# Hyena's input units in a diffusion backbone: products of 512 columns on one set of four banks, with copies on ScalarE and adds on VectorE

## The chip, the cores and the metric

The kernel runs on one core of a Trainium2 chip. Its time is what the device takes for one execution, in microseconds (us), the median of several executions. A profiled execution of the same program gives the trace that is read below.

## The reference

A backbone with two layers works on 256 latent tokens with 2048 channels and a context of 256 tokens. Layer 0 mixes tokens by attention and a short gated convolution, layer 1 by Hyena, and each layer then has an MLP. The change is in Hyena's input projection:

```python
def hyena_mixer(h, w_in, conv_w, conv_b, filt, skip):
    p = depthwise_conv(h @ w_in, conv_w) + conv_b
    x0, x1, v = jnp.split(p, 3, axis=-1)
    return x0 * bidir_long_conv(x1 * v, filt, skip)
```

`h` is 256 x 2048 and `w_in` 2048 x 6144. `bidir_long_conv` goes to frequencies, multiplies with the filter's spectrum, and goes back.

## The kernel before

Weights and activations are float32. Each is split into a high part (a rounding to the format fp32r, in which TensorE multiplies) and a low part (what the rounding left). A product is then high weight by high activation, plus high weight by low activation, plus low weight by high activation.

**Units.** All large products are cut in units of 512 output columns, numbered `u` through the kernel. A unit has four quarters `kg` of 512 input rows each. For each quarter SyncE loads 1 MB of weights (`unit`, line 415), ScalarE rounds it (`hi`, writes `w_hi`, counts `hi_done`; line 1411 for everything on ScalarE), VectorE subtracts (`lo`, line 891, writes `w_lo`, counts `lo_done`), and TensorE multiplies. `w_hi` and `w_lo` have two buffers each, so ScalarE rounds a quarter when TensorE has done the high products of the quarter two before it.

**Products.** The activations lie as `act_a[128, 16, 512]`: for each of 16 chunks of channels, 256 columns of high parts and then 256 columns of low parts, one column for a token. There are two forms:

- `gemm` (line 522): per weight tile two products of 256 columns (`a` is 0 or `T`), both into the same 256 columns of a bank of the accumulators (PSUM), and one with the low weights. The four banks `acc` hold the unit's four blocks `ft` of 128 channels. VectorE takes each block out with a copy (`sums`, `fetch`, line 931) into `summed`, and counts `psum_free`.
- `gemm_wide` (lines 579 and 605): per weight tile one product of 512 columns, whose two halves fill a bank, and one of 256 with the low weights into the first half. Units alternate between `acc` and `aux`. At the end ScalarE copies the second halves of all four banks into `summed` (`low_halves`, counts `low_copied`), and VectorE adds the first halves (`all_sums`, line 951).

Hyena's units use `gemm`, as `aux` is taken by its transforms there.

**Hyena's rounds.** There are four rounds `j`, each over 512 channels with three units: n0 (x1), n1 (v) and n2 (x0), that is, twelve units. On TensorE: n0, in whose middle the inverse transform of the round before stands (`inverse`, line 835, rounds 1 to 3; the one of round 3 stands in the next product, `U_ODOUT`); n1; n2 with a transposition in its middle (`turn`); then the forward transform (line 856). Round 0 opens with products in another order (`opening`), and is written out before the loop over rounds 1 to 3.

**Orders.** Nothing schedules: every engine runs its own instructions in the order written. On VectorE (`body`) a unit is: subtraction of its third quarter, a tile of modulation, subtraction of the fourth, a tile, subtraction of the next unit's first quarter, a tile, the copies (`fetched`), subtraction of the next unit's second quarter, then the unit's own work (`post`, the convolution, lines 1229 and 1234). After n2 comes the product with the filter's spectrum (`product`, lines 1351 to 1360), whose second half waits for a load from `k_freq` that ScalarE issues when the forward transform is done. On ScalarE (`body`) it is: rounding of the third quarter, of the fourth, of the next unit's first and of its second. Modulation (line 899) multiplies 0.5 MB tiles of weights with a vector; SyncE loads them (line 404) into two buffers between the weight loads, waits for VectorE to have used an earlier tile, and holds the loads behind it in the meantime.

Of the kernel before, what the change touches and what calls it, by code (L numbers as in the profile page):

```python
# [156 lines left out]
def bass_dit_kernel(nc, x_in, ctx_in, vec_in, tab_in, fwd_in, rope_in, inv_in, small_in, fw3_in, decay_in,  # L157
                    mod_first, mod_rest, ffn_w1, ffn_w2, ev_w_in, ev_w_out, od_w_in, od_w_out, out):
    stack = ExitStack()
    with stack:  # L160
# [349 lines left out]
        def _(pe):  # L510
            def gemm(u, rhs, ready=None, with_ctx=False, mid=None, first=False, opening=False, closing=False, banks=acc):
# [16 lines left out]
                for kg in range(4):  # L528
# [42 lines left out]
                    if kg == 1 and mid:  # L571
                        mid()

            def gemm_wide(u, rhs, ready, banks, opening=False):


                def high(kg, ft, kc):
                    k = 4 * kg + kc
                    return pe.matmul(banks[:, ft, :], w_hi[:, kg % 2, kc * 512 + ft * P:kc * 512 + ft * P + P], rhs[:, k, :],  # L579
                                     start=(k == 0), stop=False)  # L580

                s, base, per = ready or (None, 0, 0)
                for kg in range(4):
                    pe.wait_ge(hi_done, u * 4 + (kg + 1))
                    if opening:
                        for kc in range(4):
                            pe.wait_ge(s, base + 4 * kg + kc + 1)
                            for ft in range(4):
                                if kg == 0 and kc == 0:
                                    pe.wait_ge(psum_free, u * 4 + (ft - 7))  # L590
                                mm = high(kg, ft, kc)
                    else:
                        if ready is not None:
                            pe.wait_ge(s, base + per * 4 * (kg + 1))
                        for ft in range(4):
                            if kg == 0:
                                pe.wait_ge(psum_free, u * 4 + (ft - 7))
                            for kc in range(4):
                                mm = high(kg, ft, kc)
                    mm.then_inc(hi_used, 1)  # L600
                    pe.wait_ge(lo_done, u * 4 + (kg + 1))
                    for ft in range(4):
                        for kc in range(4):
                            k = 4 * kg + kc
                            mm = pe.matmul(banks[:, ft, 0:T], w_lo[:, kg % 2, kc * 512 + ft * P:kc * 512 + ft * P + P],  # L605
                                           rhs[:, k, 0:T], start=False, stop=(k == 15))
                        if kg == 3:
                            mm.then_inc(psum_full, 1)
                    if kg < 3:
                        mm.then_inc(ws_free, 1)  # L610
# [235 lines left out]
                    mm.then_inc(ut_full, 1)  # L846

            def hyena(j, first=False):
                for n in range(3):
                    gemm(j * 3 + (U_D + n), act_a, (normed, 48, 1),  # L850
                         mid=(None if first else (lambda: inverse(j - 1)), None, lambda: turn(j))[n],
                         opening=first and n == 0)
                pe.wait_ge(ut_ready, j * 2 + 2)
                for r in range(4):
                    for tt in range(2):
                        mm = pe.matmul(aux[r][:, :], fwd[:, tt, r * P:r * P + P], uT[:, tt, :],
                                       start=(tt == 0), stop=(tt == 1))
                    mm.then_inc(u_full, 1)
# [20 lines left out]
        def _(dve):  # L879
# [64 lines left out]
            def sums(u):  # L944
                for ft in range(4):
                    fetch(u, ft, center(ft))

            def all_sums(u, banks, low):

# [327 lines left out]

            def mlp_mods(q, u, layer, f0, mu, count, first_gate, xu, step, closing=False):

                low0 = 132 * layer + LOW_F0  # L1280


                for n in range(8):
                    if n == 4:
                        clear_squares(step)
                    v, tiles = u + n, share(n, 8, count)
                    gate = 80 + 96 * layer
                    if n == 7 and closing:
                        body(v, lambda: closing_residual(v, 3, gate, xu + 3, step + 13, aux), None, mu, tiles, closing=True)
                    elif n >= 4:  # L1290
                        body(v, lambda: all_sums(v, BANKS[n % 2], q * 32 + low0 + n * 4 + 4),
                             lambda: wide_residual(v, n - 4, gate, xu + (n - 4), step + (n * 4 - 15), first_gate + n - 3),
                             mu, tiles)
                    else:
                        body(v, lambda: all_sums(v, BANKS[n % 2], q * 32 + low0 + n * 4 + 4), lambda: hidden(v, n, q * 16 + f0 + n * 4), mu, tiles)

            def mlp(q, u, layer, f0, xu, step, final=False):

                low = q * 32 + 132 + LOW_F0

                for m in range(4):
                    body(u + m, lambda: all_sums(u + m, BANKS[m % 2], low + m * 4 + 4), lambda: hidden(u + m, m, q * 16 + f0 + m * 4))
                clear_squares(step)
                gate = 80 + 96 * layer
                for m in range(3 if final else 4):
                    body(u + m + 4, lambda: all_sums(u + m + 4, BANKS[m % 2], low + m * 4 + 20),
                         lambda: wide_residual(u + m + 4, m, gate, xu + m, step + m * 4 + 1))
                if final:
                    body(u + 7, lambda: closing_residual(u + 7, 3, gate, xu + 3, step + 13, aux), last=True)
# [62 lines left out]

            def hyena(j, first=False):
                for n, post in enumerate((x1_in, v_in, x0_in)):
                    body(j * 3 + (U_D + n), lambda: sums(j * 3 + (U_D + n)), lambda: post(j),
                         j + MU_D, share(n, 3, 1), slots=NARROW,
                         mid=None if n or first else (lambda: convolved(j - 1)))
                product(j)
# [6 lines left out]
            body(U_ODOUT, lambda: residual(U_ODOUT, 0, gate), lambda: x_squares(20, 120), mid=lambda: convolved(3))  # L1385
            for m in range(1, 3):
                v = m + U_ODOUT
                body(v, lambda: all_sums(v, BANKS[m % 2], m * 4 + LOW_F0 + 124),
                     lambda: wide_residual(v, m, gate, m + 20, m * 4 + 120))
            body(U_ODOUT + 3, lambda: closing_residual(U_ODOUT + 3, 3, gate, 23, 132, aux), closing=True)  # L1390
            dve.wait_ge(mv_ready, MU_F1)
# [15 lines left out]
        def _(act):  # L1407
# [15 lines left out]
                act.wait_ge(psum_full, u * 4 + 4)  # L1423
                f(summed[:, :, 1:T + 1], banks[:, :, T:2 * T], ACT.Copy).then_inc(low_copied, 4)

            def body(u, evac=None, mid=None, late_mid=None, last=False, closing=False, banks=None):
                hi(u, 2)
                if mid:
                    mid()
# [2 lines left out]
                    late_mid()  # L1432
                if not last:
                    hi(u + 1, 0)
                    if banks is not None:
                        low_halves(u, banks)
                    if not closing:
# [210 lines left out]
            def hyena(j, first=False):  # L1648
                for n in range(3):
                    body(j * 3 + (U_D + n), mid=None if n or first else (lambda: y_high(j - 1)),  # L1650
                         late_mid=(lambda: turned(j)) if n == 2 else None)
                act.dma_start(kf[:, :, :], k_dram[ds(j, 1), :, 0:4:2, :].rearrange("o p r c -> (o p) r c"))\
                    .then_inc(k_landed[0], 16)
                act.wait_ge(u_full, j * 4 + 4)
# [108 lines left out]
```

## Time and profile before

| | us |
|---|---|
| time, median of 3 runs | 2461.82 |
| lowest and highest run | 2459.9 and 2462.75 |
| the profiled execution: span from first to last instruction | 2461.7 |
| Hyena's rounds on TensorE (start of n0 in round 0 to start of `U_ODOUT`) | 1286.08 to 1624.98 |

The page gives no other time of the profiled execution than its span. In a timeline a row is a run of like instructions: start, time from the first one's start to the last one's end, engine, line, operation and tiles, and in brackets how long the engine was idle before it and what ended that. A matmul's start is exact and its end modelled, so the time of a run of products is read from start to start. An engine's instructions overlap a little at their ends.

### The profile page before, as it was taken

How to read it: one execution, taken by the hardware profiler on the slowest of the kernel's cores; microseconds unless marked ns; L12 is line 12 of the kernel's file. 1: busy time of each engine (PE TensorE's matmuls, PEld its weight loads, DVE VectorE, ACT ScalarE, POOL GpSimd, SP SyncE). 2: the span in 40 equal slices, each digit the busy share in tenths (PEclk: the TensorE clock that was granted, in tenths of full speed). 3: DMA queues.
4: the chain of work that ended last, by engine and by line, in shares of the span. 5: the costliest groups of instructions: out<-in, count | busy, mean ns of one | idle time of the engine just before them, and what ended most of it. 6: DMA issues, size and time to landing. Idle time of an engine off the chain costs nothing. (4 is left out here: it accounts for less than half of the span.)

```text
span 2461.7 us, 37186 instructions
## 1 busy us (share of the span) xinstructions
PE 2365.8 (96%) x14336; PEld 2055.0 (83%) x14336; DVE 1827.1 (74%) x2432; ACT 1020.7 (41%) x968; POOL 0.2 (0%) x4
## 2 busy tenths in 40 slices
PE   5989799998999999999989999999899999999998
PEld 2369478887888888888889989999788888888887
DVE  3557769998888888888888777775878655665565
ACT  3532334444444444444443233234444444444444
POOL 0000000000000000000000000000000000000000
PEclk7799899999999999999999999999999999999999
DMA  9887178896888888888875566555677555555552
GB/s 345 303 320 280 48 277 325 334 341 252 307 290 312 314 305 306 298 313 316 300 256 189 206 222 216 201 190 203 231 282 268 185 189 204 187 174 194 199 187 104
DMA packets 266041, 613.80 MB, mean 249 GB/s; under 512 B 12208, under 2 KB 12336, under 8 KB 265456
## 3 DMA queue, kind: packets, MB, share of 16 engines
q1 hardware_dynamic: 260992, 602.08, 68.6%
q10 hardware_dynamic: 4912, 9.77, 1.1%
q8 instruction: 102, 1.67, 0.3%
q14 instruction: 35, 0.29, 0.0%
HBM read 605.51 MB, written 6.29 MB: 249 GB/s over the span
## 5 line engine op out<-in xcount | busy, mean ns | idle before, releaser
L891 DVE TENSOR_TENSOR w_lo<-w_raw,w_hi 128x2048 fp32r<-128x2048 f32 x372 | 849.1, 2289 | 252.7 <-ACT w_hi L1411 237.9
L1411 ACT ACTIVATE w_hi<-w_raw 128x2048 fp32r<-128x2048 f32 x372 | 709.7, 1912 | 572.2 <-PE acc L522 187.8
L579 PE MATMUL acc<-act_a,w_hi 128*128 128x512 f32 x1216 | 293.9, 394 | 8.1 <-issue 4.5
L579 PE MATMUL aux<-act_a,w_hi 128*128 128x512 f32 x1216 | 290.1, 391 | 0.0
L579 PE MATMUL acc<-act_b,w_hi 128*128 128x512 f32 x1216 | 290.1, 391 | 0.0
L579 PEld LDWEIGHTS acc<-act_a,w_hi 128*128 128x128 f32 x1216 | 225.8, 190 | 54.5 <-issue 5.8
L522 PE MATMUL acc<-act_a,w_hi 128*128 128x256 f32 x1920 | 262.6, 287 | 7.3 <-DVE summed L931 4.3
L579 PEld LDWEIGHTS acc<-act_b,w_hi 128*128 128x128 f32 x1216 | 223.5, 188 | 43.2
L579 PEld LDWEIGHTS aux<-act_a,w_hi 128*128 128x128 f32 x1216 | 223.4, 188 | 43.3
L522 PEld LDWEIGHTS acc<-act_a,w_hi 128*128 128x128 f32 x1920 | 248.4, 195 | 10.8 <-issue 4.5
L579 PE MATMUL aux<-act_b,w_hi 128*128 128x512 f32 x1024 | 244.3, 391 | 0.0
L899 DVE SCALAR_TENSOR_TENSOR m_raw<-m_raw,wide 128x1024 f32<-128x1024 f32 x180 | 217.5, 1217 | 5.0 <-DMA m_raw<-mod_rest 4.8
L579 PEld LDWEIGHTS aux<-act_b,w_hi 128*128 128x128 f32 x1024 | 188.2, 188 | 36.4
L899 DVE SCALAR_TENSOR_TENSOR scr<-scr,wide 128x1024 f32<-128x1024 f32 x140 | 169.0, 1218 | 0.0
L605 PEld LDWEIGHTS acc<-act_a,w_lo 128*128 128x128 f32 x1216 | 155.9, 191 | 5.9
L605 PEld LDWEIGHTS aux<-act_a,w_lo 128*128 128x128 f32 x1216 | 155.9, 191 | 5.9
L605 PEld LDWEIGHTS acc<-act_b,w_lo 128*128 128x128 f32 x1216 | 155.9, 191 | 5.9
L605 PE MATMUL acc<-act_b,w_lo 128*128 128x256 f32 x1216 | 157.7, 283 | 0.0
L605 PE MATMUL aux<-act_a,w_lo 128*128 128x256 f32 x1216 | 157.7, 283 | 0.0
L605 PE MATMUL acc<-act_a,w_lo 128*128 128x256 f32 x1216 | 157.7, 283 | 0.0
L605 PEld LDWEIGHTS aux<-act_b,w_lo 128*128 128x128 f32 x1024 | 131.3, 191 | 5.0
L605 PE MATMUL aux<-act_b,w_lo 128*128 128x256 f32 x1024 | 132.8, 283 | 0.0
(163 smaller groups left out, 1986.1 us busy)
## 6 DMA issues: line engine op xcount, KB each, us to landing
w_raw<-ffn_w SPq DMA_DIRECT2D x256, 1024.0 KB, 7.2
m_raw<-mod_rest SPq DMA_DIRECT2D x180, 512.0 KB, 6.5
scr<-mod_rest SPq DMA_DIRECT2D x140, 512.0 KB, 7.0
w_raw<-od_w_in SPq DMA_DIRECT2D x48, 1024.0 KB, 8.1
w_raw<-ev_w_in SPq DMA_DIRECT2D x36, 1024.0 KB, 9.2
w_raw<-mod_first SPq DMA_DIRECT2D x32, 1024.0 KB, 8.8
w_raw<-ev_w_out SPq DMA_DIRECT2D x16, 1024.0 KB, 9.7
w_raw<-od_w_out SPq DMA_DIRECT2D x16, 1024.0 KB, 5.2
```

Of the source, the lines that this page charges most:

```text
L522: return pe.matmul(banks[ft][:, 0:T], w, rhs[:, k, a:a + T], start=start, stop=stop)
L579: return pe.matmul(banks[:, ft, :], w_hi[:, kg % 2, kc * 512 + ft * P:kc * 512 + ft * P + P], rhs[:, k, :], start=(k == 0), stop=False)
L605: mm = pe.matmul(banks[:, ft, 0:T], w_lo[:, kg % 2, kc * 512 + ft * P:kc * 512 + ft * P + P], rhs[:, k, 0:T], start=False, stop=(k == 15))
L891: TT(w_lo[:, kg % 2, :], w_raw[:, kg, :], w_hi[:, kg % 2, :].bitcast(F32), ALU.subtract)\
L899: STT(out=raw, in0=raw, scalar=1.0, in1=wide[:, i % 2 * 1024:i % 2 * 1024 + 1024], op0=ALU.mult, op1=ALU.mult, accum_out=m_part[:, i:i + 1 ...
L1411: return act.activation(out_, in_, func, **kw)
```

## The change

A third form, `gemm_single`, makes products of 512 columns as `gemm_wide` does, but on `acc` alone for every unit. It takes the place of `gemm` in eleven of Hyena's twelve units; n0 of round 0 stays. The emptying goes bank by bank: ScalarE copies the second half of each bank when that bank is full (`single_halves`), and VectorE adds the first half to it (`single_sums`) and frees the bank. ScalarE's copies stand between the rounding of the next unit's first and second quarter. The constants 132 to 176, 124 to 168 and so on only follow the count of `low_copied`, which Hyena now raises too.

```diff
+            def gemm_single(u, rhs, ready, mid=None):
+                s, base, per = ready
+                for kg in range(4):
+                    pe.wait_ge(hi_done, u * 4 + (kg + 1))
+                    pe.wait_ge(s, base + per * 4 * (kg + 1))
+                    for ft in range(4):
+                        if kg == 0:
+                            pe.wait_ge(psum_free, u * 4 + (ft - 3))
+                        for kc in range(4):
+                            k = 4 * kg + kc
+                            mm = pe.matmul(acc4[:, ft, :], w_hi[:, kg % 2, kc * 512 + ft * P:kc * 512 + ft * P + P], rhs[:, k, :],
+                                           start=(k == 0), stop=False)
+                    mm.then_inc(hi_used, 1)
+                    pe.wait_ge(lo_done, u * 4 + (kg + 1))
+                    for ft in range(4):
+                        for kc in range(4):
+                            k = 4 * kg + kc
+                            mm = pe.matmul(acc4[:, ft, 0:T], w_lo[:, kg % 2, kc * 512 + ft * P:kc * 512 + ft * P + P],
+                                           rhs[:, k, 0:T], start=False, stop=(k == 15))
+                        if kg == 3:
+                            mm.then_inc(psum_full, 1)
...
             def hyena(j, first=False):
-                for n in range(3):
-                    gemm(j * 3 + (U_D + n), act_a, (normed, 48, 1),
-                         mid=(None if first else (lambda: inverse(j - 1)), None, lambda: turn(j))[n],
-                         opening=first and n == 0)
+                if first:
+                    gemm(U_D, act_a, (normed, 48, 1), opening=True)
+                for n in range(1 if first else 0, 3):
+                    gemm_single(j * 3 + (U_D + n), act_a, (normed, 48, 1), mid=(lambda: inverse(j - 1), None, lambda: turn(j))[n])
...
+            def single_sums(u, low):
+                for ft in range(4):
+                    dve.wait_ge(low_copied, low + (ft + 1))
+                    TT(center(ft), acc[ft][:, 0:T], center(ft), ALU.add).then_inc(psum_free, 1)
...
-                    body(j * 3 + (U_D + n), lambda: sums(j * 3 + (U_D + n)), lambda: post(j),
+                    body(j * 3 + (U_D + n), lambda: sums(U_D) if first and n == 0 else single_sums(j * 3 + (U_D + n), j * 12 + (n * 4 + 156)), lambda: post(j),
...
+            def single_halves(u):
+                for ft in range(4):
+                    act.wait_ge(psum_full, u * 4 + (ft + 1))
+                    f(summed[:, ft, 1:T + 1], acc[ft][:, T:2 * T], ACT.Copy).then_inc(low_copied, 1)
...
                     hi(u + 1, 0)
+                    if single:
+                        single_halves(u)
                     if banks is not None:
                         low_halves(u, banks)
                     if not closing:
                         hi(u + 1, 1)
```

On ScalarE, in the loop over rounds 1 to 3, from the rounding of n0's fourth quarter to that of n1's third (`hi_used`, `lo_done`: TensorE's high products and VectorE's subtraction of the quarter two before; `landed`: the load; ISA and REGISTER_ALU rows only prepare a wait). Before:

```order
L1417 REGISTER_ALU [waits landed3]
L1411 ACTIVATE w_hi<-w_raw 128x2048 [waits lo_done,hi_used]
L1415 ISA
L1417 ISA [waits landed0]
L1411 ACTIVATE w_hi<-w_raw 128x2048 [waits lo_done,hi_used]
L1411 ACTIVATE w_hi<-w_raw 128x2048 [waits lo_done,hi_used,landed1]
L1417 REGISTER_ALU [waits landed2]
L1411 ACTIVATE w_hi<-w_raw 128x2048 [waits lo_done,hi_used]
```

and now (line 1411 has become 1444):

```order
L1450 REGISTER_ALU [waits landed3]
L1444 ACTIVATE w_hi<-w_raw 128x2048 [waits lo_done,hi_used]
L1448 ISA
L1450 ISA [waits landed0]
L1444 ACTIVATE w_hi<-w_raw 128x2048 [waits lo_done,hi_used]
L1444 ACTIVATE summed<-acc 128x256 [waits psum_full] x2
L1462 REGISTER_ALU
L1444 ACTIVATE summed<-acc 128x256 [waits psum_full]
L1462 REGISTER_ALU
L1444 ACTIVATE summed<-acc 128x256 [waits psum_full]
L1444 ACTIVATE w_hi<-w_raw 128x2048 [waits lo_done,hi_used,landed1]
```

Four copies that wait for full banks of n0 have come in ahead of the rounding of n1's second quarter (the one that waits for `landed1`).

On VectorE, in round 0, from the subtraction of n1's fourth quarter to n1's own work, where `low_copied` counts ScalarE's copies. Before:

```order
L891 TENSOR_TENSOR w_lo<-w_raw,w_hi 128x2048 [waits ws_free,hi_done]
L899 SCALAR_TENSOR_TENSOR m_raw,m_part<-m_raw,wide 128x1024 [waits m_landed0]
L931 COPY summed<-acc 128x256 [waits psum_full] x4
L891 TENSOR_TENSOR w_lo<-w_raw,w_hi 128x2048 [waits psum_full,hi_done]
L1229 TENSOR_SCALAR worked<-summed,vec 128x256 [waits psum_free]
```

and now:

```order
L919 TENSOR_TENSOR w_lo<-w_raw,w_hi 128x2048 [waits ws_free,hi_done]
L927 SCALAR_TENSOR_TENSOR m_raw,m_part<-m_raw,wide 128x1024 [waits m_landed0]
L979 TENSOR_TENSOR summed<-acc,summed 128x256 [waits low_copied] x4
L919 TENSOR_TENSOR w_lo<-w_raw,w_hi 128x2048 [waits psum_full,hi_done]
L1262 TENSOR_SCALAR worked<-summed,vec 128x256 [waits psum_free]
```

The four copies became four adds that wait for ScalarE instead of TensorE; the subtraction behind them waits for the same rounding as before (`hi_done`), and no row has changed its place.

## Rows read from the trace of the kernel before

**Rows 1.** The head of the profile's page.

```profile
span 2461.7 us, 37186 instructions
...
PE 2365.8 (96%) x14336; PEld 2055.0 (83%) x14336; DVE 1827.1 (74%) x2432; ACT 1020.7 (41%) x968; POOL 0.2 (0%) x4
```

**Rows 2.** Timeline of TensorE: two quarters in a Hyena unit, two in a wide unit.

```profile
1397.08 4.00 PE L522 MATMUL acc<-act_a,w_hi 128*128 128x256 f32 x32
...
1402.84 4.00 PE L522 MATMUL acc<-act_a,w_hi 128*128 128x256 f32 x32
...
1209.08 3.82 PE L579 MATMUL aux<-act_b,w_hi 128*128 128x512 f32 x16
...
1214.65 3.82 PE L579 MATMUL aux<-act_b,w_hi 128*128 128x512 f32 x16
```

**Rows 3.** Waits from 1280 to 1630 us: who, for whom, total, times, longest.

```profile
PE acc L522 <- DVE summed L931: 4.3, 4, 1.8
```

**Rows 4.** Timelines of VectorE (DVE), SyncE (SPq) and ScalarE (ACT), round 2, n1.

```profile
1481.70 1.45 DVE L931 COPY summed<-acc 128x256 f32<-128x256 f32 x4
...
1483.07 2.28 DVE L891 TENSOR_TENSOR w_lo<-w_raw,w_hi 128x2048 fp32r<-128x2048 f32 x1
...
1491.94 1.22 DVE L899 SCALAR_TENSOR_TENSOR m_raw<-m_raw,wide 128x1024 f32<-128x1024 f32 x1
...
1493.97 1.73 SPq L415 DMA_DIRECT2D w_raw<-od_w_in  x3
...
1501.66 1.92 ACT L1411 ACTIVATE w_hi<-w_raw 128x2048 fp32r<-128x2048 f32 x1 [7.42 <-DMA w_raw<-od_w_in]
...
1507.05 1.41 DVE L931 COPY summed<-acc 128x256 f32<-128x256 f32 x4
```

**Rows 5.** Timeline of VectorE: second half of the frequency product, rounds 0, 1 and 2.

```profile
1374.82 0.69 DVE L1351 TENSOR_TENSOR scr<-aux,scr 128x512 f32<-128x512 f32 x1 [0.47 <-DMA scr<-k_freq]
...
1460.28 0.68 DVE L1351 TENSOR_TENSOR scr<-aux,scr 128x512 f32<-128x512 f32 x1
...
1547.95 0.69 DVE L1351 TENSOR_TENSOR scr<-aux,scr 128x512 f32<-128x512 f32 x1 [1.53 <-DMA scr<-k_freq]
```

**Rows 6.** Timelines of ScalarE and VectorE after the end of a wide unit.

```profile
1209.34 1.03 ACT L1411 ACTIVATE summed<-acc 128x1024 f32<-128x1024 f32 x1 [5.58 <-PE acc L605]
...
1210.26 1.91 ACT L1411 ACTIVATE w_hi<-w_raw 128x2048 fp32r<-128x2048 f32 x1
...
1212.20 2.29 DVE L891 TENSOR_TENSOR w_lo<-w_raw,w_hi 128x2048 fp32r<-128x2048 f32 x1 [0.51 <-ACT w_hi L1411]
```

**Rows 7.** Groups of ScalarE by line and shape: busy us, mean ns, idle before.

```profile
L1411 ACT ACTIVATE rstd<-acc 128x256 f32<-128x256 f32 x5 | 1.9, 383 | 12.4 <-PE acc L622 12.4
```

**Rows 8.** Timelines of TensorE and VectorE where n1 follows n0, rounds 1 to 3.

```profile
1482.53 4.00 PE L522 MATMUL acc<-act_a,w_hi 128*128 128x256 f32 x32
...
1570.21 4.00 PE L522 MATMUL acc<-act_a,w_hi 128*128 128x256 f32 x32
...
1397.80 2.28 DVE L891 TENSOR_TENSOR w_lo<-w_raw,w_hi 128x2048 fp32r<-128x2048 f32 x1
...
1570.76 2.28 DVE L891 TENSOR_TENSOR w_lo<-w_raw,w_hi 128x2048 fp32r<-128x2048 f32 x1
```

**Rows 9.** Timeline of VectorE: four instructions of 128 x 256 with two tensors.

```profile
1472.24 1.42 DVE L1370 TENSOR_TENSOR worked<-summed,scr 128x256 f32<-128x256 f32 x4
```

**Rows 10.** Timeline of TensorE: n2 begins in rounds 2 and 3.

```profile
1507.53 5.59 PE L522 MATMUL acc<-act_a,w_hi 128*128 128x256 f32 x32 [1.80 <-DVE summed L931]
...
1594.51 4.10 PE L522 MATMUL acc<-act_a,w_hi 128*128 128x256 f32 x32 [1.10 <-DVE summed L931]
```

**Rows 11.** Windows: stretch, length, busy time of PE, PEld, DVE, ACT, POOL; PEclk; DMA share; GB/s.

```profile
1507.50:1513.00 5.50, 5.47 (x33) 5.47 (x34) 5.50 (x11) 0.00 (x0) 0.00 (x0) 0.69 0.79 277
```

**Rows 12.** Timeline of TensorE: the last inverse transform, after round 3.

```profile
1636.89 7.07 PE L835 MATMUL aux<-late,scr 128*128 128x256 f32 x32
```

More of the change, by code:

```diff
@@ L572, in gemm @@
                         mid()
+            def gemm_single(u, rhs, ready, mid=None):
[19 more added lines that the diff above has]
+                            mm.then_inc(psum_full, 1)
+                    if kg < 3:
+                        mm.then_inc(ws_free, 1)
+                    if kg == 1 and mid:
+                        mid()
             def gemm_wide(u, rhs, ready, banks, opening=False):
@@ L1278, in mlp_mods @@
             def mlp_mods(q, u, layer, f0, mu, count, first_gate, xu, step, closing=False):
-                low0 = 132 * layer + LOW_F0
+                low0 = 176 * layer + LOW_F0
                 for n in range(8):
@@ L1297, in mlp @@
             def mlp(q, u, layer, f0, xu, step, final=False):
-                low = q * 32 + 132 + LOW_F0
+                low = q * 32 + 176 + LOW_F0
                 for m in range(4):
@@ L1387, in _ @@
                 v = m + U_ODOUT
-                body(v, lambda: all_sums(v, BANKS[m % 2], m * 4 + LOW_F0 + 124),
+                body(v, lambda: all_sums(v, BANKS[m % 2], m * 4 + LOW_F0 + 168),
                      lambda: wide_residual(v, m, gate, m + 20, m * 4 + 120))
@@ L1424, in low_halves, with body @@
                 f(summed[:, :, 1:T + 1], banks[:, :, T:2 * T], ACT.Copy).then_inc(low_copied, 4)
-            def body(u, evac=None, mid=None, late_mid=None, last=False, closing=False, banks=None):
+            def single_halves(u):
+                for ft in range(4):
+                    act.wait_ge(psum_full, u * 4 + (ft + 1))
+                    f(summed[:, ft, 1:T + 1], acc[ft][:, T:2 * T], ACT.Copy).then_inc(low_copied, 1)
+            def body(u, evac=None, mid=None, late_mid=None, last=False, closing=False, single=False, banks=None):
                 hi(u, 2)
@@ L1650, in hyena @@
                     body(j * 3 + (U_D + n), mid=None if n or first else (lambda: y_high(j - 1)),
-                         late_mid=(lambda: turned(j)) if n == 2 else None)
+                         late_mid=(lambda: turned(j)) if n == 2 else None, single=not first or n > 0)
                 act.dma_start(kf[:, :, :], k_dram[ds(j, 1), :, 0:4:2, :].rearrange("o p r c -> (o p) r c"))\
```

## The prediction

> **What bounds the kernel now.** The page's head says that TensorE is busy for 96% of the span [rows 1], which would make every saved product a gain. So I read the stage that the change touches, Hyena's, where TensorE is named by the waits. First the time of products: a quarter of a unit (16 weight tiles with the high part of the weights, 16 with the low part) takes 1402.84 - 1397.08 = 5.76 us in the form with products of 256 columns and 1214.65 - 1209.08 = 5.57 us in the form with 512 [rows 2]. The new form saves 0.19 us a quarter, 0.76 a unit.
>
> Then the list of waits for this stage: TensorE waits four times, 4.3 us in all, for VectorE's copy out of the accumulators [rows 3]. Four rounds, four waits: each stands where unit n2 begins. To see what is late there I followed round 2 through the timelines [rows 4]. VectorE copies n0 out at 1481.70, subtracts for the second quarter of n1 at 1483.07, then runs the convolution, the third quarter's subtraction and, at 1491.94, a tile of modulation. SyncE had been held by that tile, and issues the weight loads of n2 at 1493.97. They let ScalarE round n2's first quarter at 1501.66; VectorE subtracts, does a last tile and copies n1 out at 1507.05; TensorE begins n2 at 1507.53 [rows 10]. From copy to copy these are 25.35 us, and none of the links is a product: TensorE needs four times 5.76 = 23.0 us for n1 and then stands still. So in this stage **VectorE's order with the loads behind it is the bound**, and TensorE's time counts only where this chain waits for TensorE.
>
> **The change part by part.** *Shorter products.* 44 quarters by 0.19 are 8.4 us on TensorE, of which I let little arrive. The four n1 end in the wait above: nothing. In n0 of rounds 1 to 3 the first two quarters end at the inverse transform, which follows VectorE's frequency product, and the last two end at a copy that VectorE begins when its own queue allows: nothing. n2's 0.76 brings the forward transform forward, and with it the load behind the second half of the frequency product. There VectorE waited 0.47 us for the load in round 0, nothing in round 1 and 1.53 in round 2 [rows 5], so rounds 0 and 2 can gain, 0.2 (between 0 and 0.47, since VectorE itself comes a little later there) and 0.76. In round 3 nothing waits behind it but TensorE, and 0.76 arrives.
>
> *Copies on ScalarE.* The four copies stand in ScalarE's order between the rounding of the next unit's first and second quarter. Each waits for its bank, the last one for the unit's very end, and the second rounding, which ran beside the unit's last low products, now stands behind it. VectorE's subtraction for that quarter, and the convolution queued after it, wait for the rounding. The wide units have this order already: TensorE starts the next unit at 1209.08 [rows 2], ScalarE copies at 1209.34 and rounds at 1210.26, VectorE subtracts at 1212.20, 3.12 us after the unit's end [rows 6]. Their copy of four banks held ScalarE for 0.92. The last bank alone takes 0.38 [rows 7], of which the next instruction hides 0.11 as in rows 6 (1209.34 + 1.03 - 1210.26), so 0.27: the subtraction comes 3.12 - 0.92 + 0.27 = 2.5 us after the end of the unit.
> At n0 to n1 that is late. The unit ended, by the start of n1, at 1397.08, 1482.53 and 1570.21 in rounds 1 to 3 [rows 2, 8]; less 0.4 for two shorter quarters, plus 2.5, the subtraction comes at 1399.2, 1484.6 and 1572.3. It came at 1397.80, 1483.07 and 1570.76 [rows 4, 8]. **The chain loses 1.4, 1.55 and 1.55 us.** At the other two boundaries VectorE comes later than that anyway (n1 of round 2 would end near 1504.4 and VectorE copies at 1507.05), and round 0's n0 is left as it was: nothing there, save the little named above. The bounds of this term are 0, if the chain has slack that I do not see, and 1.9 a round, a whole rounding.
>
> *Adds for copies on VectorE.* Four adds of 128 x 256 take 1.42 us [rows 9], four copies took 1.41 [rows 4]: no change. The adds read one operand from the accumulators; the sum takes them as equal, with 0.3 a boundary for the range.
> The Trainium skill, VectorE: DVE Perf Modes, in the section on the TRN2 errata, charges every instruction a fixed extra, so that many small tiles pay it each, and gives (N + 151)/0.96 ns for such an add; this speaks against going bank by bank. It would make an estimate of 1.70 for the four, and seven boundaries on the chain would add 2 us and bring 2468.7. The row of four in a chain disagrees, since their fixed parts overlap, and the sum goes by the row.
>
> *The clock.* The stall before n2 grows by the 0.8 that n1 is shorter, by the 0.4 that it starts earlier, and by the loss above: to some 3 to 4 us in rounds 1 to 3, and to 1.3 in round 0. After the longest stall now (1.80 us, round 2) the high products of the first quarter took 5.59 us, at a granted clock of 0.69 on the mean, a mixture of the two levels; after 1.10 us, in round 3, they took 4.10 [rows 10, 11]. So I add 1.5 for the same fall in rounds 1 and 3; round 2 has it already, and round 0 stays below. This delays n2 and the transform behind it, and costs only where the load behind that is waited for, and at the end.
>
> *Nothing else.* No transfer is added or moved, SyncE's queue holds what it held, and the renumbered counts issue nothing. PE's count of weight loads falls, off the path.
>
> **The sum, round by round, against the old times.** Round 0: the inverse comes 0.2 sooner. Round 1: -0.2 + 1.4 = +1.2 at n2; its transform +1.2 - 0.76 + 1.5 = +1.9, and since the load had no slack to speak of, the inverse +1.9 too. Round 2: +1.9 + 1.55 = +3.45 at n2; transform +3.45 - 0.76 = +2.7; VectorE would be ready at +3.45 against a load that it had waited 1.53 for, so the load decides: +2.7. Round 3: +2.7 + 1.55 = +4.2 at n2; transform +4.2 - 0.76 + 1.5 = **+4.9**. After it TensorE has no wait, not even at its last inverse [rows 12], so this stays to the end. The profiled execution's span is 2461.7 us [rows 1], which is the median of the three runs (2461.82) to 0.1; nothing more is listed around it. Forecast: 2461.8 + 4.9 = **2466.7 us**.
>
> **Rivals.**
> 1. *TensorE's time counts* (faster). If the waits of rows 3 came from something that moves with TensorE, such as the loads being released by its products, n1's and n0's savings would arrive: 2461.8 - 8.4 = 2453.4. For it: 96% busy, and wide units with the same order on ScalarE run without a stall. Against: the chain of rows 4 holds no product. It decides if TensorE's stall before n2 does not grow. Chance 0.06.
> 2. *The loss is taken in* (no change). The loads of n2 took 7.7 us from issue to use in round 2, and this varies; if the loss at n0 to n1 is nearer 0 than 1.5, only the gains stand: -0.2, then -1.0 at round 2's transform, -1.7 at the end, 2460.1; with half of the loss and no fall of the clock, 2462. Chance 0.13.
> 3. *The clock falls longer* (slower still). With a fall in round 0 too (+1.0 at the next inverse) and falls twice as long (another 1.5 in each of rounds 1 to 3, passed on through the transform), 2466.7 + 1.0 + 3 x 1.5 = 2472.2; with part of it, 2470. For it: the stalls become longer than any in this stage now. Against: the one fall here cost 1.5 and no more. Chance 0.12.
> 4. The change not doing what it says I leave out: wide units show the 512 products at work on the same operands.
>
> The forecast's case has 0.69; without the added falls of the clock it ends at +2.8, 2464.6, with round 0's fall near 2468, with adds of 0.3 more a boundary at 2468.8; so its own range is 2464 to 2469.
>
> **How the numbers follow.** The range for 8 in 10 takes in that case, the upper half of rival 2 and the lower part of rival 3: 2460.5 to 2469.5. A measurement of this kernel can tell about 0.2%, 4.9 us, and the forecast lies just on that bound. So rival 1 is faster, 0.06; slower are rival 3 and about half of the forecast's case, 0.47; the rest, 0.47, is no change that can be told.
>
> **What would show it.** Right: in rounds 1 to 3 VectorE idles about 1.5 us between the adds for n0 and the subtraction after them, released by ScalarE's rounding, where it ran on without a gap; TensorE's four waits before n2 grow from 4.3 to some 12 us in all; high products at half clock open n2 in rounds 1, 2 and 3; quarters of 5.57 us. Wrong: no idle time there, or loads of n2 landing as early as now; waits before n2 that have shrunk (rival 1); the subtraction less than 2 us behind the unit's end (rival 2); cold products through whole quarters (rival 3).

## The result, and the profile after

| | us |
|---|---|
| before, median of 6 runs | 2462.28 (2459.9 to 2463.73) |
| changed, median of 6 runs | 2469.63 (2466.97 to 2472.01) |
| ratio | 1.0032, 95% interval 1.0022 to 1.0043 |
| profiled execution of the changed kernel: its time, its span | 2470.01, 2468.2 |

The changed kernel is slower by 7.35 us, 0.3%. The forecast was 2466.7 with a range up to 2469.5: the direction and the mechanism came out, the forecast size (4.9 us) was two thirds of what was measured, and the time lies just outside the range. The page's head, which answers to [rows 1], shows the two sides at once: TensorE is busy for 5 us less, and the span is 6.5 us longer.

```profile
span 2468.2 us, 35870 instructions
...
PE 2360.7 (96%) x13632; PEld 2021.0 (82%) x13632; DVE 1828.3 (74%) x2432; ACT 1034.7 (42%) x1012; POOL 0.2 (0%) x4
```

Timeline of TensorE in the changed kernel: two quarters of n1 in round 1, then where n2 begins in rounds 0 to 3 (against [rows 2, 10]).

```profile
1401.35 3.82 PE L586 MATMUL acc<-act_a,w_hi 128*128 128x512 f32 x16
...
1406.92 1.32 PE L586 MATMUL acc<-act_a,w_hi 128*128 128x512 f32 x5
...
1335.25 3.90 PE L586 MATMUL acc<-act_a,w_hi 128*128 128x512 f32 x16 [1.31 <-DVE summed L979]
...
1422.72 5.53 PE L586 MATMUL acc<-act_a,w_hi 128*128 128x512 f32 x16 [4.50 <-DVE summed L979]
...
1511.24 5.53 PE L586 MATMUL acc<-act_a,w_hi 128*128 128x512 f32 x16 [3.93 <-DVE summed L979]
...
1600.09 5.54 PE L586 MATMUL acc<-act_a,w_hi 128*128 128x512 f32 x16 [4.24 <-DVE summed L979]
```

A quarter takes 1406.92 - 1401.35 = 5.57 us, as the wide units' did. But n2 waits for VectorE's adds as it waited for the copies, three times about 4 us, and the first 16 products then take 5.53 where they take 3.90 in round 0. The list of waits has the sum (it was 4.3 in [rows 3]). The granted clock is 1.00 in the 3.4 us behind the start of n2 in round 0, and 0.54, 0.57 and 0.56 on the mean in rounds 1 to 3, near the lower of the two levels, 1.2 and 2.4 GHz:

```profile
PE acc L586 <- DVE summed L979: 14.0, 4, 4.5
```

```profile
1335.25:1338.65 3.40, 3.40 (x15) 2.83 (x16) 3.30 (x5) 0.91 (x1) 0.00 (x0) 1.00 0.84 294
1422.70:1426.10 3.40, 3.38 (x8) 2.62 (x9) 3.40 (x6) 0.00 (x0) 0.00 (x0) 0.54 0.65 216
1511.20:1514.60 3.40, 3.35 (x9) 2.63 (x10) 3.40 (x5) 0.00 (x0) 0.00 (x0) 0.57 0.71 241
1600.05:1603.45 3.40, 3.36 (x9) 2.65 (x10) 3.40 (x5) 0.00 (x0) 0.00 (x0) 0.56 0.71 239
```

What makes n2 late is in the timelines of ScalarE, VectorE and SyncE in round 2, n1 (against [rows 4]):

```profile
1483.53 1.82 ACT L1444 ACTIVATE summed<-acc 128x256 f32<-128x256 f32 x4 [3.10 <-PE acc L593]
1485.24 1.91 ACT L1444 ACTIVATE w_hi<-w_raw 128x2048 fp32r<-128x2048 f32 x1
...
1484.30 1.50 DVE L979 TENSOR_TENSOR summed<-acc,summed 128x256 f32<-128x256 f32 x4
1487.18 2.29 DVE L919 TENSOR_TENSOR w_lo<-w_raw,w_hi 128x2048 fp32r<-128x2048 f32 x1 [1.38 <-ACT w_hi L1444]
...
1498.10 1.72 SPq L415 DMA_DIRECT2D w_raw<-od_w_in  x3
...
1505.37 1.92 ACT L1444 ACTIVATE w_hi<-w_raw 128x2048 fp32r<-128x2048 f32 x1 [9.15 <-DMA w_raw<-od_w_in]
...
1510.77 1.42 DVE L979 TENSOR_TENSOR summed<-acc,summed 128x256 f32<-128x256 f32 x4
```

ScalarE waits for n0's banks, copies, and rounds n1's second quarter only at 1485.24; VectorE, done with its adds, stands idle for 1.38 us and subtracts at 1487.18, where it ran on without a gap before. From there the chain is the old one: SyncE's loads of n2, ScalarE's rounding when they land, VectorE's adds for n1, n2.

### The profile page after: what moved, and what is told of

Same layout as the page of the kernel before. It is cut to its first block and busy times, and to the rows that moved or that the text cites. A ratio compares the mean times of both kernels' runs of the same rounds, so it can differ in the third digit from the quotient of the medians.

```text
span 2468.2 us, 35870 instructions
## 1 busy us (share of the span) xinstructions
PE 2360.7 (96%) x13632; PEld 2021.0 (82%) x13632; DVE 1828.3 (74%) x2432; ACT 1034.7 (42%) x1012; POOL 0.2 (0%) x4
## 5 line engine op out<-in xcount | busy, mean ns | idle before, releaser
L607 PE MATMUL acc<-act_a,w_hi 128*128 128x512 f32 x1216 | 293.7, 394 | 8.4 <-issue 4.5
L607 PEld LDWEIGHTS acc<-act_a,w_hi 128*128 128x128 f32 x1216 | 225.7, 190 | 54.6 <-issue 5.8
L586 PE MATMUL acc<-act_a,w_hi 128*128 128x512 f32 x704 | 175.7, 403 | 14.1 <-DVE summed L979 14.0
L586 PEld LDWEIGHTS acc<-act_a,w_hi 128*128 128x128 f32 x704 | 133.1, 193 | 43.3 <-DVE summed L979 13.6
L1444 ACT ACTIVATE summed<-acc 128x256 f32<-128x256 f32 (+1 forms) x82 | 54.5, 682 | 229.4 <-PE acc L633 213.7
```

Source lines behind the costliest of these rows:

```text
L586: mm = pe.matmul(acc4[:, ft, :], w_hi[:, kg % 2, kc * 512 + ft * P:kc * 512 + ft * P + P], rhs[:, k, :], start=(k == 0), stop=False)
L1444: return act.activation(out_, in_, func, **kw)
```

## The experiments

Theory A, that of the prediction: the loss arises where n1 follows n0, from the order on ScalarE, and reaches n2 through VectorE's queue and the loads behind it. Theory B: it lies elsewhere, as in the adds, in contention, or in the new form as such. Some expectations have a Theory C, that the loads of n2 land later; experiment 9 takes it up. The last three runs are the two kernels again, for more profiles of them. The edits are shown against the changed kernel; where the number of ScalarE's copies changes, the constants that count them follow. Ratios are to the kernel before, run beside each experiment on the same chip.

**1. The old form for n0, the new one for n1 and n2.**

```diff
-                if first:
-                    gemm(U_D, act_a, (normed, 48, 1), opening=True)
-                for n in range(1 if first else 0, 3):
-                    gemm_single(j * 3 + (U_D + n), act_a, (normed, 48, 1), mid=(lambda: inverse(j - 1), None, lambda: turn(j))[n])
+                gemm(j * 3 + U_D, act_a, (normed, 48, 1), mid=None if first else (lambda: inverse(j - 1)), opening=first)
+                for n in range(1, 3):
+                    gemm_single(j * 3 + (U_D + n), act_a, (normed, 48, 1), mid=(None, None, lambda: turn(j))[n])
...
```

> n0 of rounds 1 to 3 goes back to products of 256 columns and VectorE's copies; n1 and n2 keep the new form (8 units). Theory A (the whole loss arises where n1 follows n0, because ScalarE's copies stand ahead of the rounding of n1's second quarter): VectorE's subtraction there again runs right behind the copies, no idle time of 1.4 us; the chain is back at its old length and n2's shorter products bring the inverse forward by some 0.8 in rounds 0 and 2: between 0 and 2 us below the kernel before. Theory B (the emptying bank by bank costs at every boundary): 8 of 11 units keep it, so two thirds of the loss stay, +4 to +5 us. Theory C (the loads of n2 land later, by 0.6 us a round, because a modulation tile's load is issued 1.1 us sooner behind them): if that came from n1's shorter products it stays, +1.5 to +2 us over Theory A.

Measured: 2460.4 us (2457.6 to 2464.57, 11 runs), ratio to before 0.9988 (0.9979 to 0.9997). The loss is gone, and the eight units gain 2.4 us, a little more than expected.

**2. The new form for n0 alone**, in rounds 1 to 3; n1 and n2 keep products of 256 columns.

```diff
                 if first:
                     gemm(U_D, act_a, (normed, 48, 1), opening=True)
-                for n in range(1 if first else 0, 3):
-                    gemm_single(j * 3 + (U_D + n), act_a, (normed, 48, 1), mid=(lambda: inverse(j - 1), None, lambda: turn(j))[n])
+                else:
+                    gemm_single(j * 3 + U_D, act_a, (normed, 48, 1), mid=lambda: inverse(j - 1))
+                for n in range(1, 3):
+                    gemm(j * 3 + (U_D + n), act_a, (normed, 48, 1), mid=(None, None, lambda: turn(j))[n])
...
```

> Only n0 of rounds 1 to 3 in the new form, n1 and n2 in the old one. Theory A: the loss of 1.4 to 1.5 us a round is all here, and nothing of n2's gain: stalls before n2 of 2.5 to 3.5 us, the clock falls in rounds 1 to 3, and the time is as high as the change's or higher, +6 to +9 us. Theory B: three units of eleven, +2 us. Theory C (later loads from n1's shorter products): 1.5 to 2 us below Theory A.

Measured: 2470.17 us (2467.12 to 2474.52, 8 runs), ratio 1.0028 (1.0018 to 1.0039). By themselves three units of the eleven make all of the loss, and the other eight a small gain. TensorE's wait for VectorE, by the lists of waits from 1280 to 1635 us, first of experiment 1, then of experiment 2:

```profile
PE acc L586 <- DVE summed L978: 6.7, 4, 2.4
```

```profile
PE acc L522 <- DVE summed L961: 10.7, 4, 3.7
```

The 6.7 are more than the 4.3 before although the time is less: n1 is shorter there, and the wait takes that in.

**3. ScalarE's copies behind the rounding** of the next unit's second quarter, everything else as changed.

```diff
                     hi(u + 1, 0)
-                    if single:
-                        single_halves(u)
...
                         hi(u + 1, 1)
+                    if single:
+                        single_halves(u)
```

> The change with ScalarE's copies behind the rounding of the next unit's second quarter instead of ahead of it. Theory A: at n0 to n1 the rounding is done when the unit ends, the four copies run from there, and VectorE's four adds follow each copy, so its subtraction comes some 1.8 us after the unit's end instead of 2.5: 0.7 us a round are given back, 2 to 3 us in all, at +4 to +5 us; TensorE now waits some 0.5 us for the first bank at n0 to n1. Theory B (the cost is in the emptying itself): no change against the changed kernel, +7.

Measured: 2465.28 us (2460.56 to 2469.64, 11 runs), ratio 1.0007 (0.9998 to 1.0016). VectorE's subtraction in round 2 comes at 1484.41, 1.73 us after the end of n0 (1483.56 - 0.88 = 1482.68). The wait before n2 shrinks, and a new one comes where n1 follows n0, three times 0.88 us, since the banks are now emptied later. The kernel is 2.4 us above the one before where 4 to 5 were expected: the first products of n2 are slow in round 1 alone (5.54 us), and take 3.92 in rounds 2 and 3. Timeline of TensorE, round 1:

```profile
1395.78 3.93 PE L586 MATMUL acc<-act_a,w_hi 128*128 128x512 f32 x16 [0.88 <-DVE summed L979]
...
1420.89 5.54 PE L586 MATMUL acc<-act_a,w_hi 128*128 128x512 f32 x16 [2.58 <-DVE summed L979]
```

**4. The load of n2 ahead of the tile that held it.** If the chain is VectorE's order and the loads behind it, one can also take the load out of the chain: SyncE issues the next unit's first quarter ahead of the third modulation tile of the unit before, all in Hyena.

```diff
+                    if kg == 0 and held:
+                        mod_tiles(before[2:4], old or slots)
                     if kg < 2:
                         mod_tiles(before[2 * kg + 4:2 * kg + 6], old or slots)
-                    else:
+                    elif kg == 2 or not late:
                         mod_tiles(own[2 * kg - 4:2 * kg - 2], slots)
```

`late` and `held` are set for Hyena's units, and `held` for the first unit behind them, so that each tile is still done once and in the same order.

> The change, with SyncE issuing the load of the next unit's first quarter ahead of a unit's third modulation tile, where it was held by that tile. Theory A in its wider form (the stage is bound by VectorE's order with the loads that SyncE issues late): the chain loses its link through the loads, TensorE's stalls before n2 (14 us in all) nearly vanish and the clock stays up; the loss at n0 to n1 is then covered by n1's products, so the 512 columns pay: 2450 to 2454 us, 8 to 12 below the kernel before. If VectorE's own work were the bound without the loads, the stalls stay and it ends within 2 us of the changed kernel.

Measured: 2449.67 us (2447.38 to 2449.96, 5 runs), ratio 0.994 (0.9926 to 0.9953): 13 us faster than the kernel before, 20 faster than the changed one. TensorE waits for VectorE's adds no more, and n2 begins at full clock in every round. The inverse transforms, one a round, show the round's length; timeline of TensorE:

```profile
1376.28 7.17 PE L866 MATMUL aux<-late,scr 128*128 128x256 f32 x32 [0.16 <-DVE scr L1396]
...
1458.37 7.17 PE L866 MATMUL aux<-late,scr 128*128 128x256 f32 x32
...
1540.61 7.17 PE L866 MATMUL aux<-late,scr 128*128 128x256 f32 x32 [0.36 <-DVE scr L1396]
```

VectorE's idle time of 1.38 us ahead of n1's second quarter is still there in round 2, and costs nothing here: at the next boundary VectorE now comes early enough to wait for n1's banks (timeline of VectorE; the second row begins with the adds for n1).

```profile
1478.96 2.29 DVE L922 TENSOR_TENSOR w_lo<-w_raw,w_hi 128x2048 fp32r<-128x2048 f32 x1 [1.38 <-ACT w_hi L1447]
...
1498.10 1.86 DVE L982 TENSOR_TENSOR summed<-acc,summed 128x256 f32<-128x256 f32 x4 [0.98 <-ACT summed L1447]
```

**5. The same early load in the kernel before.**

> The kernel before, with the load of the next unit's first quarter issued ahead of the third modulation tile. My theory (the stall before n2 is the chain of VectorE's order and the loads behind it): TensorE's four waits on VectorE's copies in Hyena (4.3 us) and the fall of the clock in round 2 go, some 5 to 6 us, so 2456 to 2458; beside the 2449.7 of the same edit in the changed kernel the 512 columns are then worth about 8 us, what 44 quarters save on TensorE alone. Rival: the early loads help only the new form, and this kernel stays at 2462; then the early loads do something else than I think.

Measured: 2454.84 us (2452.48 to 2456.96, 6 runs), ratio 0.9968 (0.9956 to 0.998). A little below what was expected. Its timeline of TensorE:

```profile
1378.99 7.17 PE L838 MATMUL aux<-late,scr 128*128 128x256 f32 x32
...
1462.83 7.07 PE L838 MATMUL aux<-late,scr 128*128 128x256 f32 x32
...
1546.57 3.61 PE L838 MATMUL aux<-late,scr 128*128 128x256 f32 x16
```

From the inverse transform after round 0 to the one after round 2 it is (1546.57 - 1378.99) / 2 = 83.8 us a round here and, with 512 columns, (1540.61 - 1376.28) / 2 = 82.2 in experiment 4. The same in the kernel before is (1551.69 - 1378.56) / 2 = 86.6 and in the changed one (1555.12 - 1377.29) / 2 = 88.9; first two rows before, then two of the changed kernel:

```profile
1378.56 7.17 PE L835 MATMUL aux<-late,scr 128*128 128x256 f32 x32 [0.37 <-DVE scr L1360]
...
1551.69 7.17 PE L835 MATMUL aux<-late,scr 128*128 128x256 f32 x32
...
1377.29 7.17 PE L863 MATMUL aux<-late,scr 128*128 128x256 f32 x32 [0.64 <-DVE scr L1393]
...
1555.12 7.17 PE L863 MATMUL aux<-late,scr 128*128 128x256 f32 x32 [0.85 <-DVE scr L1393]
```

So the same 512 columns cost 2.3 us a round with the loads in the chain, and give 1.6 with them out of it, of the 12 x 0.19 = 2.3 that TensorE alone saves. By the medians the gain over all rounds is 5.2 us, by the two spans (2455.2 and 2446.6) 8.6; some 8 were expected. The medians are the better measure, as the profiled execution of this experiment was the slowest of its six runs.

**6. The early load and ScalarE's copies behind the rounding** (experiments 3 and 4 together).

> The changed kernel with the early loads and with ScalarE's copies behind the rounding of the next unit's second quarter. With the early loads no chain is late any more, so the order on ScalarE should hardly matter: 2449 to 2451, as with the early loads alone. Rival: the copies, 1.9 us later, hold up TensorE at each boundary by the 0.88 seen at n0 to n1 without the early loads, up to eleven times: 2455 to 2459.

Measured: 2455.04 us (2451.63 to 2457.7, 10 runs), ratio 0.997 (0.9961 to 0.998). The rival came true: TensorE waits 0.88 us at the boundaries from n0 to n1 and from n1 to n2, seven in all with 0.97 for one in round 0. Two of them:

```profile
1395.98 3.93 PE L589 MATMUL acc<-act_a,w_hi 128*128 128x512 f32 x16 [0.88 <-DVE summed L982]
...
1503.16 3.92 PE L589 MATMUL acc<-act_a,w_hi 128*128 128x512 f32 x16 [0.88 <-DVE summed L982]
```

With 7 x 0.88 = 6.2 us on top of 2449.67 that is 2455.9. The changed kernel's order on ScalarE is the right one, once the loads come in time.

**7 and 8. The price of the clock.** Fourteen products of 512 columns more on TensorE ahead of n2 in rounds 1 to 3 keep it at work in the stall; their result is used by nothing.

```diff
+            def fill():
+                for _ in range(14):
+                    pe.matmul(aux[3][:, :], act_a[:, 0, 0:P], act_a[:, 1, :], start=True, stop=True)
...
+                    if n == 2 and not first:
+                        fill()
                     gemm_single(j * 3 + (U_D + n), act_a, ...
```

> The changed kernel with 14 products of 512 columns more on TensorE in rounds 1 to 3, ahead of n2, into a bank that nothing reads there: 14 x 0.21 to 0.23 = about 3.1 us of work in stalls of 3.9 to 4.5. If the falls of the granted clock cost what I charged them (1.5 in each of rounds 1 to 3, all or nearly all of it passed on), the first products of n2 take 3.9 to 4.1 instead of 5.5 us and the time falls by 3 to 4.5 us, to 2465 to 2466.5. Rival: what the clock costs is taken in behind n2, by the loads of the frequency product, and the time stays at 2469 to 2470.

Measured: 2465.53 us (2462.08 to 2470.47, 11 runs), ratio 1.0015 (1.0006 to 1.0024). As a second execution with a profile:

> The changed kernel with the 14 products ahead of n2 in rounds 1 to 3, once more. Nothing in it touches the loads before they land; so if its 7.26, 6.72 and 7.07 us were scatter, they come nearer to 7.6 now and the time is nearer 2467; if the loads are again 0.6 below those of the changed kernel, it is the clock of TensorE, or what hangs on it, that slows them, and the time is again 5 to 6 us below the changed kernel.

Measured: 2465.72 us (2462.35 to 2470.43, 10 runs), ratio 1.0012 (1.0003 to 1.0022). The changed kernel on the same chips took 2471.19 and 2469.95 (below), so work that is thrown away saves 5.7 and 4.2 us, each known to some 2 to 3 us. Timeline of TensorE in the second one, round 1:

```profile
1423.03 3.36 PE L878 MATMUL aux<-act_a 128*128 128x512 f32 x14
1427.50 3.94 PE L586 MATMUL acc<-act_a,w_hi 128*128 128x512 f32 x16 [1.10 <-DVE summed L985]
```

The products behind the stall take 3.94 us, not 5.53. Three falls at the 1.5 that the prediction charged are 4.5, between the two. The loads of n2 (here and below the time from SyncE's issue to ScalarE's rounding of the first quarter) took 7.26, 6.72 and 7.07 us in the first and 7.88, 7.51 and 7.22 in the second, so those of the first were scatter. The time did not follow them: 2467 was expected in that case.

**9. Tile 5 held back.** In the changed kernel the loads of n2 took longer than before in round 1, and SyncE issues a tile's load 2.7 us behind them (1408.78 and 1411.49) where it was 3.8 (1408.70 and 1412.52). Timelines of SyncE and ScalarE, first three rows before, then three of the changed kernel:

```profile
1408.70 1.80 SPq L415 DMA_DIRECT2D w_raw<-od_w_in  x3
1412.52 0.34 SPq L404 DMA_DIRECT2D m_raw<-mod_rest  x1
1415.29 1.91 ACT L1411 ACTIVATE w_hi<-w_raw 128x2048 fp32r<-128x2048 f32 x1 [6.49 <-DMA w_raw<-od_w_in]
...
1408.78 1.85 SPq L415 DMA_DIRECT2D w_raw<-od_w_in  x3
1411.49 0.34 SPq L404 DMA_DIRECT2D m_raw<-mod_rest  x1
1416.85 1.91 ACT L1444 ACTIVATE w_hi<-w_raw 128x2048 fp32r<-128x2048 f32 x1 [9.72 <-DMA w_raw<-od_w_in]
```

Here that tile's load comes one step of modulation later.

```diff
-                        sp.wait_ge(m_steps, mu * 8 + (i - 1))
+                        sp.wait_ge(m_steps, mu * 8 + (i if i == 5 else i - 1))
```

> The changed kernel with SyncE issuing tile 5's load of 0.5 MB one step of modulation later. Theory: in rounds 1 to 3 the loads of n2 take 7.7 us from issue to use, where they took 7.1 before, because the tile's load is issued 2.7 us behind them and no longer 3.8; held back, they take 7.0 to 7.1, n2 begins earlier, and the time falls by 1 to 2 us, to 2467.5 to 2468.5. Rival: the load times only scatter from run to run; then they stay at 7.3 to 7.7 and the time at 2469 to 2470, or above, if the late tile itself is waited for.

Measured: 2471.83 us (2469.08 to 2473.98, 5 runs), ratio 1.0036 (1.0023 to 1.005). The theory falls, and with it Theory C's reason. Timelines of SyncE and ScalarE, round 1:

```profile
1412.10 1.97 SPq L415 DMA_DIRECT2D w_raw<-od_w_in  x3
1426.06 0.89 SPq L404 DMA_DIRECT2D m_raw<-mod_rest  x2
...
1420.42 1.91 ACT L1444 ACTIVATE w_hi<-w_raw 128x2048 fp32r<-128x2048 f32 x1 [9.94 <-DMA w_raw<-od_w_in]
```

No tile is issued until 14 us behind the loads, and ScalarE still rounds 1420.42 - 1412.10 = 8.32 us after their issue; in rounds 2 and 3 it is 6.96 and 7.65.

**10 to 12. The two kernels again**, for a second and third profile.

> The changed kernel once more, on the same chip as the other three, as their measure: 2469 to 2470, stalls before n2 of 1.3, 4.5, 3.9 and 4.2 us within 0.5. If the load times of n2 belong to the order of issue, they come again as 6.8, 8.1, 7.3 and 7.6 within 0.4, with a mean of rounds 1 to 3 near 7.7; if they scatter, another round has the 8.1.

Measured: 2471.19 us (2468.44 to 2471.86, 6 runs), ratio 1.0033 (1.0021 to 1.0045), stalls before n2 of 1.32, 4.56, 3.89 and 3.84 us, loads of 6.84, 8.13, 7.23 and 7.23. The loads came as an order of issue would have them, the time 1.2 above the 2469 to 2470 that were expected.

> The changed kernel a third time with a profile, for its loads of n2: 8.1 in round 1 and a mean near 7.6 if they belong to its order; otherwise round 1 comes down below 7.8. Time 2469 to 2471.

Measured: 2469.95 us (2467.32 to 2473.81, 6 runs), ratio 1.0035 (1.0023 to 1.0048), stalls of 1.29, 4.29, 3.66 and 3.01 us, loads of 6.81, 7.91, 7.01 and 6.40. The mean of near 7.6 that was expected of a fixed order did not come, and one fall of the clock is missing (last section).

> The kernel before, once more with a profile, for its loads of n2 alone. If they belong to the order of work, they take 6.6, 7.7 and 7.0 us in rounds 1 to 3 again, mean near 7.1; if they scatter from execution to execution by some 0.4 each, the rounds change places and the mean may be anywhere from 6.8 to 7.5. Time as before.

Measured: 2462.25 us (2459.38 to 2466.34, 10 runs), ratio 0.9999 (0.999 to 1.0009), loads of n2 in rounds 1 to 3 of 7.07, 6.34 and 7.55 us. Its span is 2458.9 and not 2461.7, and n2 of round 2 begins after a short stall and at full clock (against [rows 10]):

```profile
1505.28 4.10 PE L522 MATMUL acc<-act_a,w_hi 128*128 128x256 f32 x32 [0.46 <-DVE summed L931]
```

So loads of one size from one queue scatter between 6.3 and 8.3 us, and rounds change places, except that round 1 of the changed kernel has 8.07, 8.13 and 7.91, against 6.59 and 7.07 before. Even that is not fixed: experiments 7 and 8 have the same order up to that load, and it took 7.26 and 7.88.

## Why the prediction was right in its mechanism and wrong in its size

**The bound.** Right. TensorE's saved time was worth little while VectorE's order and the loads behind it set the pace: the eight units of experiment 1 save TensorE 8 x 0.76 = 6.1 us, and the time fell by 2.4. Rival 1 is out, as the waits grew, and experiment 4 shows it from the other side: with the load out of the chain the waits are gone.

**Copies on ScalarE.** Right in place and size. The forecast was that the chain loses 1.4, 1.55 and 1.55 us where n1 follows n0. The subtraction came at 1397.87, 1487.18 and 1575.68; counted from the inverse transform in the middle of that n0, it is later than the old one by 1.34, 1.51 and 1.49 (in round 2: 1487.18 - 1466.60 = 20.58, against 1483.07 - 1464.00 = 19.07). Behind the end of n0, by the start of n1, it comes by 2.19, 2.40 and 2.38, where 2.5 was worked out. Experiments 1 and 2 show that this boundary carries the loss: with it alone the time is 2470.2, without it 2460.4; experiment 3, that it is the order on ScalarE. Rival 2, that the loss is taken in, is out.

**Adds for copies.** Right: four adds took 1.41 to 1.50 us, the copies 1.41 to 1.45. By the page of the Trainium skill, VectorE: DVE Perf Modes, in the section on the TRN2 errata, it would be 1.70 (an estimate, as in the prediction). The trace agrees for one add, 0.41 to 0.43 us each against the 0.42 that its formula gives (an estimate too), and disagrees for four in a row, with the 1.42 of the row at 1510.77: each begins before the one in front of it has ended.

**The clock.** Right in size: a fall costs 1.5 to 1.6 us behind the stall in three executions (5.38 to 5.54 against 3.90; 1.5 was charged), and experiments 7 and 8 give back 4.2 to 5.7 for up to three. Rival 3 is out for this kernel: n2 of round 0 begins without a fall, and none lasts past the first quarter's high products. A longer fall does exist, in experiment 9 (last section). But "round 2 has it already" is true of the one execution that the prediction read, and not of the next.

**The sum.** This is the step that failed: terms that the prediction put at nothing, the time of the loads first of all, were not nothing. Times of TensorE counted from the start of n0 in round 0, means of the three profiled executions of the changed kernel less those of the two of the kernel before, beside the forecast's steps:

| from, to | forecast | measured |
|---|---|---|
| start to the inverse transform after round 0 | -0.2 | -0.67 |
| to n2 of round 1 | +1.4 | +2.54 |
| to the inverse after round 1 | +0.7 | +1.19 |
| to n2 of round 2 | +1.55 | +1.68 |
| to the inverse after round 2 | -0.75 | +0.30 |
| to n2 of round 3 | +1.5 | +1.31 |
| to the last inverse | +0.7 | +0.44 |
| sum | +4.9 | +6.80 |

Three terms, less a gain in round 0, make the difference of 1.9. Two of them are loads whose time in one execution was taken as given.

- *The load of n2 in round 1: +1.2.* "No transfer is added or moved, SyncE's queue holds what it held" took the load's time as given. It took 8.04 us on the mean of three executions, 6.83 on the mean of two before, and this stands on the chain in full. That tile 5's load causes it is refuted by experiment 9; what does stays open. One more thing sets these rounds apart in the traces: less than a microsecond ahead of that issue one packet of 0.02 MB moves in the queue for instructions, in all six traces with this order (the three of the changed kernel, experiments 7 to 9; loads of 7.26 to 8.32 us), and none does in the two of the kernel before or in experiments 1 to 3 (6.59 to 7.80). No run varies it by itself, and the two ranges overlap.
- *The fall of the clock in round 2: about 0.7, of the 1.05 in the row.* In one of the two profiled executions of the kernel before it is there, and in the other, where the load of n2 took 6.34 us in place of 7.69, it isn't. The added price is then between 0 and 1.5.
- *The load behind the second half of the frequency product in round 1: +0.4.* The prediction passed the transform's delay on as it was, since the load "had no slack to speak of". The transform did move as forecast (0.79 against n2, 0.74 was summed). But in all three executions VectorE waited for the load, which came into use 8.09 to 8.27 us after ScalarE had issued it; in the two of the kernel before it had landed when VectorE came, 7.92 and 7.63 us after the issue. Here the first of the three:

```profile
1462.86 0.69 DVE L1384 TENSOR_TENSOR scr<-aux,scr 128x512 f32<-128x512 f32 x1 [1.20 <-DMA scr<-k_freq]
```

In round 0 the change gained 0.47 more than forecast: the load that VectorE had waited for there ([rows 5], and 0.92 in the second execution) was in time in two of the three executions. The rest is below 0.3 a step. After the last inverse nothing changes, as forecast: it began at 1643.32 here and 1636.89 before [rows 12], 6.4 us apart, and the two spans are 6.5 apart.

```profile
1643.32 7.07 PE L863 MATMUL aux<-late,scr 128*128 128x256 f32 x32
```

**The base.** The forecast was added to 2461.8. The runs lie about 1.8 us above the spans of their profiles (2470.01 and 2468.2 here), so the execution that was read took some 2463.5, 1.2 above the median of 2462.28: it was one of the longer ones, the one with the fall. The 0.7 of the second term is part of this, not beside it. The range leaned on its steps as if they were those of every execution, and so ended 0.13 us below the median that was measured.

## What to carry to other kernels

Before shortening the work of a busy engine, follow the chain from its longest wait: here an edit of SyncE's order that moves one load a unit was worth 20 us with the 512 columns (2469.63 to 2449.67, the fastest version here) and 8 without, and the 512 columns alone lost 7. Work that is handed to an engine which is idle on the mean is paid for where it stands in that engine's order: four short copies ahead of a rounding cost 1.5 us a round. And read a second execution before counting a load, or a fall of the clock, as a fixed part of a chain.

## What was not expected of the hardware

The length of TensorE's stall alone does not tell whether the granted clock falls behind it. Before n2 it fell after 1.80 us (kernel before, round 2), 2.58 (experiment 3, round 1), 2.95 and 3.45 (experiment 2, rounds 3 and 1), and not after 1.86 and 2.37 (experiment 1, rounds 2 and 1), nor 3.58 (experiment 9, round 2), nor 3.01 in the third execution of the changed kernel. Timeline of TensorE, and the window behind the stall, for the last of these:

```profile
1599.03 3.93 PE L586 MATMUL acc<-act_a,w_hi 128*128 128x512 f32 x16 [3.01 <-DVE summed L979]
```

```profile
1599.00:1602.40 3.40, 3.37 (x15) 2.80 (x16) 3.40 (x5) 0.00 (x0) 0.00 (x0) 1.00 0.70 248
```

From 3.66 us on every stall before n2 was followed by a fall. What decides between 1.8 and 3.6 no run shows. Nor is the price of a fall fixed: behind the longest stall, in round 1 of experiment 9, the first 16 products took 6.54 us, 2.6 more than at full clock.

```profile
1426.29 6.54 PE L586 MATMUL acc<-act_a,w_hi 128*128 128x512 f32 x16 [4.72 <-DVE summed L979]
```
